# Compression stage: VectorE's first differences of a unit, one item later in its program

## The edit

A unit's first differences leave the place behind its own last copy. They now stand behind VectorE's copies of the first item of the next unit, and those of the last unit stand behind the loop. Nothing else is changed: the instructions, their operands and their waits are the same.

```diff
             for k in read_chunks(v, 1, odd_read):
                 u = items[k][0]
+                if u and k == units[u][2][0]:
+                    for x in units[u - 1][2]:
+                        first_difference(x)
                 if k == units[u][2][-1]:
                     if u in FIRST:
                         bias_columns(units[u][0])
-                    for x in units[u][2]:
-                        first_difference(x)
                     if u:
                         for hh in range(2):
                             sums(u - 1, hh)
                         late(u - 1)
                     if u >= 2:
                         out(u - 2)
+            for x in units[NU - 1][2]:
+                first_difference(x)
             for hh in range(2):
                 sums(NU - 1, hh)
             late(NU - 1)
```

## The computation

```python
def _compress(kraw, w1, b1, w2, b2, pe):
    ...
    ch = kp.reshape(B, n_ch, CMP_STRIDE, NSA_KV_HEADS, HEAD_DIM)
    w1r = w1.reshape(CMP_RATIO, CMP_STRIDE, HEAD_DIM, CMP_HIDDEN)
    parts = jnp.einsum('bnsgd,rsdh->rbngh', ch, w1r)
    n_cmp = n_ch - CMP_RATIO + 1
    h = parts[0, :, 0:n_cmp]
    for r in range(1, CMP_RATIO):
        h = h + parts[r, :, r:r + n_cmp]
    h = h + (pe.reshape(-1) @ w1) + b1
    out = jax.nn.gelu(h) @ w2 + b2
```

## Where the time went without the edit

| | before |
|---|---|
| median of 3 runs | 2317.55 us (2317.26 to 2320.11) |
| the profiled execution's own time | 2322.77 us |
| its span | 2320.4 us |
| TensorE matmul busy | 2204.0 us (95% of the span) |
| VectorE busy | 942.7 us (41%) |
| ScalarE busy | 674.9 us (29%) |
| GpSimd busy | 709.9 us (31%) |
| mean granted TensorE clock | 0.974 |

### One profiled run, no edit

The page is one execution under the profiler, slowest core; times in us unless marked ns, Lnnn a source line. Parts: engine busy times, 40 slices in busy tenths (PEclk is TensorE's granted clock), DMA queues, the critical chain, the costliest instruction groups (busy, mean ns, idle before and its releaser), DMA issues. The chain is left out here.

```text
span 2320.4 us, 35744 instructions
## 1 busy us (share of the span) xinstructions
PE 2204.0 (95%) x14922; PEld 1942.1 (84%) x14922; DVE 942.7 (41%) x1853; ACT 674.9 (29%) x1422; POOL 709.9 (31%) x425
## 2 busy tenths in 40 slices
PE   5998999999999899987999999999999999999997
PEld 3997787856777699977989997789998989898995
DVE  5114333255667610479320255665223232332327
ACT  3202222124556512346312311232211212121213
POOL 2322222111111131145311241644523334242426
PEclk8999999988999999988999999999999999999998
DMA  7564433372000051000331132222201011021202
GB/s 256 189 216 166 155 121 134 126 278 108 31 31 11 1 149 43 19 8 22 94 92 37 38 108 78 82 102 73 83 28 55 29 54 56 28 62 33 70 19 93
DMA packets 137399, 195.95 MB, mean 84 GB/s; under 512 B 15105, under 2 KB 106171, under 8 KB 132638
## 3 DMA queue, kind: packets, MB, share of 16 engines
q1 hardware_dynamic: 129031, 150.60, 20.1%
q0 software_dynamic: 8208, 43.07, 5.3%
HBM read 171.56 MB, written 26.36 MB: 85 GB/s over the span
## 5 line engine op out<-in xcount | busy, mean ns | idle before, releaser
L3222 PE MATMUL PS<-part_hi,w_ff_hi 128*128 128x344 f32 x1024 | 329.0, 321 | 0.0
L3222 PE MATMUL PS<-part_hi,w_ff_lo 128*128 128x344 f32 x1024 | 326.9, 319 | 0.0
L3222 PE MATMUL PS<-part_lo,w_ff_hi 128*128 128x344 f32 x1024 | 326.7, 319 | 0.0
L3222 PEld LDWEIGHTS PS<-part_hi,w_ff_hi 128*128 128x128 f32 x1024 | 192.5, 188 | 5.5 <-issue 5.1
L3222 PEld LDWEIGHTS PS<-part_lo,w_ff_hi 128*128 128x128 f32 x1024 | 192.2, 188 | 0.3
L3222 PEld LDWEIGHTS PS<-part_hi,w_ff_lo 128*128 128x128 f32 x1024 | 192.4, 188 | 0.0
L3346 POOL TENSOR_TENSOR w_ff_lo<-w_raw,w_ff_hi 128x1024 fp32r<-128x1024 f32 x42 | 101.2, 2409 | 283.8 <-ACT w_ff_hi L3299 283.8
L3399 DVE TENSOR_SCALAR conv_sb<-up_sb,conv_wT 128x1024 f32<-128x1024 f32 x22 | 41.5, 1888 | 279.5 <-ACT up_dec L3313 279.5
L3263 PE MATMUL PS<-w_down_hi,act_hi 128*128 128x512 f32 x352 | 139.7, 397 | 0.0
L3263 PE MATMUL PS<-w_down_lo,act_hi 128*128 128x512 f32 x352 | 138.7, 394 | 0.0
L3263 PE MATMUL PS<-w_down_hi,act_lo 128*128 128x512 f32 x352 | 138.5, 394 | 0.0
(11 more groups left out here) (532 smaller groups left out, 4878.5 us busy)
## 6 DMA issues: line engine op xcount, KB each, us to landing
w_or_ada<-w_ada SPq DMA_DIRECT2D x8, 2048.0 KB, 10.5
w_raw<-w_up SPq DMA_DIRECT2D x22, 512.0 KB, 4.7
w_raw<-w_gate SPq DMA_DIRECT2D x22, 512.0 KB, 4.0
w_raw<-w_down SPq DMA_DIRECT2D x22, 512.0 KB, 3.5
w_ada_sb<-w_ada SPq DMA_DIRECT2D x4, 2048.0 KB, 17.7
w_merge_raw<-w_in SPq DMA_DIRECT2D x16, 512.0 KB, 4.0
w_hg_raw<-w_in SPq DMA_DIRECT2D x14, 512.0 KB, 3.6
h_hi_rows<-h_hi SPq DMA_DIRECT2D x1, 4128.0 KB, 13.4
```

What stands on the lines that cost most here:

```text
L3222: last = pe.matmul(PS[:, bank(e), 0:cols], r(wt[:, s, k, :]), r(ht[:, k, t0:t0 + cols]), start=k + i == 0, stop=k == KD - 1 and i == 2)
```

## A guess before measuring

TensorE was taken to bound the kernel where the change acts, with VectorE and GpSimd in the shadow of layer 1. The terms 7 + 4.4 + 2.7 - 2 gave about 12 us more: 2330 us, range 2324 to 2335 us.

## Measured

The edit cost 1.8% of the run time.

The kernel after takes 2359.11 us (median of 4 runs, 2356.0 to 2363.03), against 2317.5 us in the same comparison: slower by a factor of 1.0177 (95% interval 1.0164 to 1.0189). That is 41.6 us, more than three times the 12 us of the sum that was predicted, and outside the predicted range.

The account below looks back on a forecast made before the run.

Parts of the forecast that it names:

- VectorE's wait for GpSimd: Ahead of a first difference, 2.23 us: already in the shadow of layer 1, so taking it away buys nothing.
- The length of the pair: Six two-item units followed by another: two differences of 1.23 us end at 275.1 against 273.88, 1.2 us each, 7 in all.
- the forecast's three terms, 7 + 4.4 + 2.7: Delays of layer 1 in us: 7 in six two-item units, 4.4 in unit 4, 2.7 in the last unit.
- Unit 4, forecast at 4.4 us: Followed by the short prompt unit, whose transposes hide almost nothing: differences end at 303.9 against a start at 299.51.
- The last unit, forecast at 2.7: No transposes in front; differences follow the addition ending at 432.73 and end at 435.2 against 432.54: 2.7 us.
- At the beginning: TensorE's 2.34 us wait for copies behind unit 0's first difference: the copies now come first, about 2 us won.
- The two units with one item: Units with one item were claimed to hide their short difference, adding nothing to the sum.
- All behind the stage moved along: Everything after the delays was expected to move with the sum of about 12 us.
- the order effect: Layer 1 starts later because first differences stand behind copies of the next unit's first item; net about 12 us more.
- The way to the other side that was named: Transposes hide six middle units' differences, a later transfer wait swallows the rest: about 2317 us; chance of within 0.2%: 0.05.

## Looking back

### Why the prediction missed the size

**The direction and its mechanism were right.** The stage works through ten units of one or two items each. Layer 1 of a unit, its main matmuls on TensorE, waits for the unit's first differences (subtractions on VectorE, one for each item), and the change put these behind copies that end only when TensorE has finished, or nearly finished, the transposes in front of that layer. Before the change nothing waited for a first difference; after it TensorE waited eight times, 28.1 us in all. VectorE's wait for GpSimd, which the change takes away (2.23 us ahead of a difference), lay in the shadow of layer 1 and bought nothing.

**The length of the pair was mis-sized.** The forecast took a unit's two first differences as 2 x 1.23 us, read where they stood before, and let them end 1.2 us behind the point where TensorE could go on. At the new place GpSimd starts a subtraction of its own, the later difference of the next unit, 0.1 us behind the first of the two. The instructions of both engines read two inputs from SBUF, and they went one after the other: 1.23 us for VectorE, 3.30 for GpSimd (2.36 when alone), and the second difference held until then, 3.35. The pair took 4.50 us, and the wait was 3.3 to 3.4 us in place of 1.2 in each of six units. With the change kept and GpSimd made to wait until VectorE had done the pair, the pair took 2.36 us and the waits fell to 14.3 us in all (the forecast's three terms, 7 + 4.4 + 2.7, give 14.1); in the six units, whose waits were then 1.2 to 1.3 us, the clock also stayed up, and the kernel took 2335.7 us. The kernel before showed a sign of it: one later difference that started 0.13 us behind a first difference took 3.28 us.

**The clock was not in the sum at all.** The forecast counted a wait as its own length, and gave no reason why nothing should follow it. Behind waits of 2.9 to 5.3 us the granted clock stood at 0.50, the modulation rows (16 matmuls which in six units come first behind the wait) took up to 3.64 us in place of 1.92, and 16.9 us were lost so in eight units. With TensorE's waits filled with transposes that nobody reads, and all else as after the change, the rows took 1.92 us again and the kernel 2343.4 us. The Trainium skill ("TensorE: Matmul & The Clock Gate", section "Part 1: The HAM clock gate") tells of a gate that halves TensorE's clock when it has been idle and gives it back under activity; the windows behind the waits agree, with 0.50 and then 1.00. Here too the kernel before showed a sign, on a line that the forecast used: behind TensorE's wait of 2.34 us at the beginning of the stage the granted clock fell to 0.50, and 16 transposes took 3.30 us; after the change, without that wait, they took 1.06 + 1.25 us.

**The other terms held.** Unit 4, forecast at 4.4 us, waited 4.28 us without the contention between VectorE and GpSimd (5.34 with it). The last unit, forecast at 2.7, waited 2.9 us, of which 0.4 was there before. At the beginning, where the change removes a wait and 2 us were forecast to be won, 2.5 us were won before layer 1 of unit 0, and 0.4 more in it as the clock stayed up. The two units with one item hid their short difference. All behind the stage moved along, as forecast: 42.5 us in the compression stage, 41.6 in the kernel.

**The main cause of the slowdown** is thus the dependency of layer 1 on differences issued too late, made about three and a half times as costly by two effects: the contention of the pair with GpSimd and the half clock behind the waits. With both taken away (GpSimd waiting for the pair, and TensorE's waits filled) the kernel took 2328.5 us, 10.4 us more than the kernel before; each alone left it at 2335.7 and 2343.4 us, against 2359.1. The range, 2324 to 2335 us, held the order effect alone. The way to the other side that was named, a later transfer that swallows the delay, is not seen: the stage's delay went through to the end.

### What to carry to other kernels

When an instruction moves to a new place, read what runs on the other engines at that place, not only how long the instruction took at the old one: two elementwise instructions on VectorE and GpSimd, each with two inputs in SBUF, may run one after the other. A new wait of TensorE can cost more than its length: those of 2.9 to 5.3 us here cost 1.3 to 2.9 us more each at half clock, those of 1.2 to 1.3 us cost nothing more. So look at the granted clock behind each wait, in the kernel before as well. In a sum over units, such small terms add up: 2 us of contention in six units and 2 us of clock in eight made some 30 of the 41.6 us.

### What was not expected of the hardware

Waits of the same length did not cost the same clock: six waits of 3.3 to 3.4 us cost between 1.3 and 2.9 us. And where TensorE's waits were filled with transposes, with GpSimd left as it was, the clock stood low under the 20 transposes of the last unit although TensorE had been idle for only 0.29 us just ahead (stretch and length; busy time of PE, PEld, DVE, ACT and POOL; granted clock; DMA share; GB/s):

```profile
457.30:461.40 4.10, 3.99 (x20) 3.83 (x20) 2.66 (x4) 0.00 (x0) 0.00 (x0) 0.58 0.00 0
```

With the waits filled and GpSimd made to wait as well, the same 20 transposes, behind the same 0.29 us, took 2.40 us at a granted clock of 1.00. The instructions in front of them were the same, so the length of that idle time alone does not settle it; what does was not tried.
